# Output-projection matmuls of the next tile, issued in units between the steps of the current tile's norms

### Which function is being tuned?

```python
mix_x = finish_mixer(parts_x, hf_x, hb_x, rows, GRID_W, p)   # ends in: return m @ p['w_out']
x = x + ga1_x * rmsnorm(mix_x, g_post_mix[i])
fx = conv_ffn(rmsnorm(x, g_pre_ffn[i]) * (1.0 + sc2_x) + sh2_x, rows, GRID_W, p)
x = x + ga2_x * rmsnorm(fx, g_post_ffn[i])

def rmsnorm(x, g):
    y = xf * lax.rsqrt(jnp.mean(xf * xf, axis=-1, keepdims=True) + EPS)
    return (y * g).astype(x.dtype)

def conv_ffn(h, rows, cols, p):
    g, u = jnp.split(h @ p['w_up'], 2, axis=-1)
    g = <3x3 depthwise convolution of g over the rows x cols grid> + p['ffn_conv_b']
    return (jax.nn.gelu(g) * u) @ p['w_down']
```

### What was edited?

`do_mix` is split into 16 units for a tile (8 chunks x 2 token pieces), each with a TensorE part (the weight load where it is due, and 8 matmuls) and a ScalarE part (the copy from PSUM). `pump(n)` issues the next n copies and then matmul parts until 5 units are open. After the first `norm_rstd` of a tile, `pump(0)` issues the matmuls of 5 units; after `x1`, `pump(4)` issues 4 copies and more matmuls; a hook in the second `norm_rstd` issues one copy behind each chunk's square and add; `pump(4)` behind that norm issues the last 4 copies, ahead of the activations that write `hf`. The first tile's `do_mix(0)`, and the amount of work, are as before.

```diff
--- before.py
+++ after.py
@@ -709,7 +709,7 @@
         dg_ctr = [0]
         gp_ctr = [0]
 
-        def norm_rstd(src_fn, ntok, reads_fn):
+        def norm_rstd(src_fn, ntok, reads_fn, hook=None):
             subs = [(0, min(512, ntok))] + ([(512, ntok - 512)] if ntok > 512 else [])
             for c in range(8):
                 if c == 0:
@@ -718,6 +718,8 @@
                     sq = sq2[c % 2]
                     act(sq[:, 0:ntok], src_fn(c), AF.Square, reads_fn(c), ["sq2_%d" % (c % 2)])
                     tt("dve", ssum2[:, 0:ntok], ssum2[:, 0:ntok], sq[:, 0:ntok], ALU.add, ["ssum2", "sq2_%d" % (c % 2)], ["ssum2"])
+                if hook is not None:
+                    hook(c)
             for (so, sn) in subs:
                 b = nextbank()
                 mm(ps[b][:, 0:sn], ones, ssum2[:, so:so + sn], True, True, ["ones", "ssum2"], ["ps%d" % b])
@@ -732,27 +734,47 @@
 
         first_mix = [True]
 
-        def do_mix(tl):
+        def mix_units(tl):
             r0, ntok, tok0, subs = geom(tl)
             par = tl % 2
             mtl = sorted({min(3, (tok0 + so) // 512) for so, sn in subs} | {min(3, (tok0 + so + sn - 1) // 512) for so, sn in subs})
+            units = []
             for oc in range(8):
-                wi = wo_ctr[0] % 3
-                wo_ctr[0] += 1
-                extra = (LRUTOK + C1W_OLD) if first_mix[0] else []
-                P.dma("sp", woutb[wi], woutS[oc], reads=["wc_all"], writes=["wo%d" % wi] + extra, slot="wo%d" % wi)
                 for (so, sn) in subs:
-                    b = nextbank()
-                    for k in range(8):
-                        mm(ps[b][:, 0:sn], woutb[wi][:, k * 128:(k + 1) * 128],
-                           m3[:, k, tok0 + so:tok0 + so + sn], k == 0, k == 7, ["wo%d" % wi] + MT(mtl), ["ps%d" % b])
-                    extra2 = []
-                    if oc == 0 and so == 0:
-                        extra2 = ["f%d_%d" % (par, q) for q in range(8)]
-                        if first_mix[0] or tl == 1:
-                            extra2 = extra2 + ["sg%d_%d" % (p_, i) for p_ in range(2) for i in range(2)] + ["t12%d_%d" % (p_, i) for p_ in range(2) for i in range(2)] + HY_OLD
-                    first_mix[0] = False
-                    act(mix3s[par][:, oc, so:so + sn], ps[b][:, 0:sn], AF.Identity, ["ps%d" % b], ["mix%d_%d" % (par, oc)] + extra2)
+                    st_ = {}
+
+                    def pe_fn(oc=oc, so=so, sn=sn, st_=st_):
+                        if so == 0:
+                            wi = wo_ctr[0] % 3
+                            wo_ctr[0] += 1
+                            extra = (LRUTOK + C1W_OLD) if first_mix[0] else []
+                            P.dma("sp", woutb[wi], woutS[oc], reads=["wc_all"], writes=["wo%d" % wi] + extra, slot="wo%d" % wi)
+                            wo_cur[0] = wi
+                        wi = wo_cur[0]
+                        b = nextbank()
+                        st_["b"] = b
+                        for k in range(8):
+                            mm(ps[b][:, 0:sn], woutb[wi][:, k * 128:(k + 1) * 128],
+                               m3[:, k, tok0 + so:tok0 + so + sn], k == 0, k == 7, ["wo%d" % wi] + MT(mtl), ["ps%d" % b])
+
+                    def act_fn(oc=oc, so=so, sn=sn, st_=st_):
+                        b = st_["b"]
+                        extra2 = []
+                        if oc == 0 and so == 0:
+                            extra2 = ["f%d_%d" % (par, q) for q in range(8)]
+                            if first_mix[0] or tl == 1:
+                                extra2 = extra2 + ["sg%d_%d" % (p_, i) for p_ in range(2) for i in range(2)] + ["t12%d_%d" % (p_, i) for p_ in range(2) for i in range(2)] + HY_OLD
+                        first_mix[0] = False
+                        act(mix3s[par][:, oc, so:so + sn], ps[b][:, 0:sn], AF.Identity, ["ps%d" % b], ["mix%d_%d" % (par, oc)] + extra2)
+                    units.append((pe_fn, act_fn))
+            return units
+
+        wo_cur = [0]
+
+        def do_mix(tl):
+            for pe_fn, act_fn in mix_units(tl):
+                pe_fn()
+                act_fn()
 
         do_mix(0)
         for tl in range(4):
@@ -770,19 +792,36 @@
                 P.dma("sp", xt13[:, c, 0:ntok], xT3[:, c, tok0:tok0 + ntok], writes=["xt1_%d" % c, "x1_%d" % c] + (extra if c == 0 else []),
                       slot="xt1_%d" % c)
             norm_rstd(lambda c: mix3[:, c, 0:ntok], ntok, lambda c: [MIXT(c)])
-            if tl + 1 < 4:
-                do_mix(tl + 1)
+            pend = mix_units(tl + 1) if tl + 1 < 4 else []
+            pend_pe = [u[0] for u in pend]
+            pend_act = [u[1] for u in pend]
+            inflight = [0]
+
+            def pump(nact):
+                for _ in range(nact):
+                    if pend_act:
+                        pend_act.pop(0)()
+                        inflight[0] -= 1
+                while pend_pe and inflight[0] < 5:
+                    pend_pe.pop(0)()
+                    inflight[0] += 1
+
+            pump(0)
             for c in range(8):
                 tm = tm2[c % 2]
                 tt("dve", tm[:, 0:ntok], mix3[:, c, 0:ntok], rstd2[:, 0:ntok], ALU.mult, [MIXT(c), "rstd2"], ["tm2_%d" % (c % 2)])
                 stt(xt13[:, c, 0:ntok], tm[:, 0:ntok], GG1[:, c:c + 1], xt13[:, c, 0:ntok], ALU.mult, ALU.add,
                     ["tm2_%d" % (c % 2), "der", "xt1_%d" % c], ["x1_%d" % c])
-            norm_rstd(lambda c: xt13[:, c, 0:ntok], ntok, lambda c: ["x1_%d" % c])
+            pump(4)
+            norm_rstd(lambda c: xt13[:, c, 0:ntok], ntok, lambda c: ["x1_%d" % c], hook=lambda c: pump(1))
+            pump(4)
             for c in range(8):
                 tm = tm2[c % 2]
                 tt("dve", tm[:, 0:ntok], xt13[:, c, 0:ntok], rstd2[:, 0:ntok], ALU.mult, ["x1_%d" % c, "rstd2"], ["tm2_%d" % (c % 2)])
                 act(hf3[:, c, 0:ntok], tm[:, 0:ntok], AF.Identity, ["tm2_%d" % (c % 2), "der", "modfm"], ["hf%d" % c],
                     bias=MOD(3, c, 0), scale=A2[:, c:c + 1])
+            while pend_act or pend_pe:
+                pump(1)
             HF = ["hf%d" % c for c in range(8)]
             if tl == 3:
                 for gi in range(4):
```

### What did one profiled run look like?

How to read it: one execution, slowest core, us unless ns; L and a number is a source line. 1 busy time by engine, 2 the same in 40 slices (tenths; PEclk the granted TensorE clock), 3 DMA queues, 4 the chain that set the end, 5 groups by cost and what they waited for, 6 DMA issues and landing times.

```text
span 2132.3 us, 21495 instructions; the slowest of 8 cores (2114.0 to 2132.3 us)
## 1 busy us (share of the span) xinstructions
PE 1402.2 (66%) x6418; PEld 612.7 (29%) x6418; DVE 1228.2 (58%) x1486; ACT 835.3 (39%) x1246; POOL 69.7 (3%) x155
## 2 busy tenths in 40 slices
PE   4764675456666567999767764577654876727665
PEld 0113232113222223444333322233222432313222
DVE  0232457846665564323259963499735898269962
ACT  0235221058878882111244322444224432244321
POOL 0000111010100001000000000000000000000000
PEclk9885898778887779999979887699886998859987
DMA  8750343243441003221323313232124221233212
GB/s 256 255 177 1 48 62 50 39 69 59 69 77 34 10 1 60 40 40 20 99 74 99 120 41 110 106 99 80 66 95 146 81 98 50 89 123 99 95 63 99
DMA packets 51249, 175.94 MB, mean 83 GB/s; under 512 B 5312, under 2 KB 6720, under 8 KB 49088
## 3 DMA queue, kind: packets, MB, share of 16 engines
q1 hardware_dynamic: 39312, 137.34, 19.4%
q0 software_dynamic: 11824, 37.23, 11.5%
HBM read 203.38 MB, written 29.36 MB: 109 GB/s over the span
## 4 chain that ended last, share of the span: by engine, by line
PE 35%; issue 26%; DVE 18%; ACT 12%; DMA 5%; SPq 1%; DVEq 1%; ACTq 0%; POOL 0%; POOLq 0%
PE ps L228 35%; ACT arena L236 11%; DVE arena L248 9%; DVE arena L239 9%; DMA arena<-wmod 2%; ACT L236 1%; DMA arena<-win 1%; DMA arena<-woutS 1%; DMA arena<-wdnS 1%; SPq L98 1%; DVEq L132 1%; DVE arena L580 1%; DVE arena L603 0%; ACTq L132 0%; POOL arena L251 0%
## 5 line engine op out<-in xcount | busy, mean ns | idle before, releaser
L228 PE MATMUL ps<-arena 128*128 128x512 bf16 (+5 forms) x6418 | 1402.2, 381 | 706.8 <-DVE arena L239 424.6
L228 PEld LDWEIGHTS ps<-arena 128*128 128x128 bf16 (+2 forms) x6418 | 612.7, 107 | 1495.4 <-issue 994.7
L239 DVE TENSOR_TENSOR arena<-arena 128x512 f32<-128x512 f32 (+10 forms) x375 | 406.1, 1100 | 620.9 <-ACT arena L236 601.7
L248 DVE SCALAR_TENSOR_TENSOR arena<-arena 128x512 f32<-128x512 f32 (+3 forms) x851 | 605.6, 779 | 94.0 <-ACT arena L236 84.4
L236 ACT ACTIVATE arena<-ps 128x512 f32<-128x512 f32 (+5 forms) x494 | 242.6, 499 | 837.4 <-PE ps L228 821.6
L236 ACT ACTIVATE arena<-arena 128x512 f32<-128x512 f32 (+9 forms) x468 | 394.7, 861 | 226.2 <-DVE arena L248 137.2
L236 ACT ACTIVATE arena<-ps,arena 128x512 f32<-128x512 f32 (+2 forms) x232 | 133.9, 666 | 165.1 <-PE ps L228 164.6
L239 DVE TENSOR_TENSOR arena<-ps,arena 128x512 f32<-128x512 f32 x64 | 44.3, 692 | 152.0 <-ACT arena L236 152.0
L236 ACT ACT_TABLE_LOAD x52 | 66.7, 1283 | 47.7 <-PE ps L228 17.1
L239 DVE TENSOR_TENSOR arena<-arena,ps 128x512 bf16<-128x512 f32 x128 | 81.4, 680 | 3.3 <-ACT arena L236 1.9
L251 POOL MEMSET arena<- 128x32 f32 (+16 forms) x44 | 14.2, 332 | 1218.1 <-DVE arena L248 760.7
(11 more groups left out here) (8 smaller groups left out, 4.9 us busy)
## 6 DMA issues: line engine op xcount, KB each, us to landing
arena<-wupS SPq DMA_DIRECT2D x96, 512.0 KB, 3.8
arena<-wmod SPq DMA_DIRECT2D x12, 2048.0 KB, 13.2
arena<-wdnS SPq DMA_DIRECT2D x32, 768.0 KB, 4.5
wupS<-wup POOLq DMA_DIRECT2D x24, 512.0 KB, 17.0
arena<-win POOLq DMA_DIRECT2D x40, 256.0 KB, 5.4
arena<-xT SPq DMA_DIRECT2D x4, 2048.0 KB, 17.4
arena<-woutS SPq DMA_DIRECT2D x32, 256.0 KB, 3.8
outT<-arena SPq DMA_DIRECT2D x4, 2048.0 KB, 7.8
```

What stands on the lines that cost most here:

```text
L228: P.op("pe", lambda e: e.matmul(out, lhsT, rhs, start=start, stop=stop), reads, writes)
L239: P.op(eng, lambda e: e.tensor_tensor(out=out, in0=in0, in1=in1, op=op), reads, writes)
L248: P.op("dve", lambda e: e.scalar_tensor_tensor(out=out, in0=in0, scalar=scalar, in1=in1, op0=op0, op1=op1), reads, writes)
```

### How fast was the old version?

| | before |
|---|---|
| two timed runs | 2134.45 and 2223.2 us (median 2178.83) |
| the profiled execution | 2133.81 us |
| its span on the slowest core | 2132.3 us |
| spans of the 8 cores | 2114.0 to 2132.3 us |
| busy: PE, DVE, ACT (slowest core) | 1402.2, 1228.2, 835.3 us |
| chain that ended last: PE, issue, DVE, ACT, DMA | 35%, 26%, 18%, 12%, 5% |
| mean granted TensorE clock, core 3 | 0.834 |

### What did the forecast say?

Between tiles the second norm's chain bounds, delayed by ScalarE's 16 copies, then by TensorE's 16 units before the ones matmul. Gains of 3.5, 8 and 8 us, summed as 20, take 2134 to 2114 us, range 2098 to 2135.

### Faster or slower?

The kernel now needs 1.3% less time.

| | before | after |
|---|---|---|
| median of the timed runs | 2138.04 us (6 runs) | 2109.47 us (7 runs) |
| median without the disturbed executions | 2135.67 us (4 runs) | 2109.24 us (6 runs) |
| the profiled execution | 2133.81 us | 2110.3 us |
| its span on the slowest core (core 3 both times) | 2132.3 us | 2108.8 us |
| median of the 8 cores' spans | 2125.3 us | 2102.5 us |

The ratio after to before is 0.9874, with a 95% interval of 0.9859 to 0.9889: 1.3% faster, beyond the uncertainty.

A forecast was written before the change was run, and what follows sets the result against it.

The forecast's parts named there:

- The wait can't vanish: Second norm, third tile: VectorE's wait shrinks but stays, as squares and copies share ScalarE and the ones matmul follows 16 units.
- two limits that stay: Third tile: ScalarE's eight chunks at about 1.25 us end near 1630; TensorE's 16 units hold the ones matmul until about 1631.5.
- the first four copies: Third tile, ahead of the second norm's squares: done about 1619.9, 0.7 us before VectorE is free, so squares can start.
- The size of each tile: Net gain at each boundary: first tile 3.5 us (at most 5.2), second and third about 8 each, fourth none.
- 9 us gained up to the ones matmul: Third tile, second norm: the ones matmul starts at about 1631.5 instead of 1640.8, 9 us gained before any giveback.
- 20 us: Whole kernel: the sum of the tiles' net gains, taken from the profiled 2134 us to give 2114, 0.9%.
- 0.8 us given back per tile: Ahead of hf: the last four copies take 1.82 us where ScalarE idled only 1.02, so 0.8 is lost.
- The way in which it could have ended slower: Tile boundaries: slow interleaved matmuls delay the ones matmul, copies before hf add some 2 us each: 2141 us; slower, chance 0.03.
- the first pair's pace: TensorE's interleaved matmuls, in the slower case: about 3.7 us for a pair of units, at a low granted clock.

### Why was the prediction right?

The main cause is ScalarE's program order. In the kernel before, the 16 copies of the next tile's projection stood ahead of the second norm's squares and came at TensorE's pace, so VectorE, and behind it the whole ConvFFN, waited 4.5, 13.9 and 13.0 us in the three tiles (medians over the 8 cores); with four copies ahead and the others between the squares it waits 0, 2.4 and 2.5. With 12 of the 16 put back ahead of the squares, and TensorE's order untouched, the kernel took 2126.02 us, against 2109.47 changed and 2138.04 before, and the wait was back at 9.1 and 8.3 us in the second and third tile. TensorE's order is the same before and after; no matmul was moved against another. Nor is the gain a better fed TensorE: its pass over a tile's 128 matmuls took 19.6 and 18.1 us before in the second and third tile, and 19.9 and 18.6 after (medians).

The Trainium skill, "TensorE: Matmul & The Clock Gate" (the table at its head, engine queue depth), calls ScalarE's queue a strict FIFO. The trace agrees: before, on core 3 in the third tile, the first chunk of `x1` was made by 1608.1 us, and its square, behind the copies, began at 1632.3.

Point by point:

- **The wait can't vanish: right in the second and third tile; in the first it did vanish.** The prediction named two limits that stay. The first, that squares and copies share ScalarE, shows as 0.4 and 0.1 us of slower adds. The second, that the ones matmul still stands behind all 16 units, is the one that counts: in both tiles and on all 8 cores it starts right behind the last unit, 1.6 to 3.0 us after the last add. The wait of 2.4 and 2.5 us that is left ahead of the first add is for the first four copies, which the prediction took to be done 0.7 us before VectorE is free; as the ones matmul starts later still, it costs nothing.
- **The size of each tile: right on the median core, too low on the slowest.** The prediction had net gains of 3.5, 8 and 8 us, 19.5, written as 20. Over the 8 cores the medians are 4.6, 8.5 and 8.8, 21.9 in all. On core 3, the core that the prediction read, they are 5.2, 12.2 and 11.3 us (the stretches of 36.8, 49.3 and 46.2 became 31.6, 37.1 and 34.9), and 4.9 us of that is spent because core 3 came to its first product of `x1` that much later, at 1076.0 instead of 1071.1.
- **9 us gained up to the ones matmul: a little high on the median core, too low on core 3.** The prediction had the ones matmul start at TensorE's end of the 16 units as before, 25.3 us behind the first product of `x1` (1606.2 to 1631.5). It starts 27.1 and 25.9 us behind it in the second and third tile (medians), against 35.4 and 34.5 before, so 8.3 and 8.5 are gained; on core 3 it is 12.0 and 11.1. TensorE's timeline on core 3 in the third tile, three rows before and one after (its 132 are the 128 matmuls and the four of the ones matmul, without a gap):

```profile
1612.45 10.61 PE L228 MATMUL ps<-arena 128*128 128x512 bf16 x64 [7.81 <-DMA arena<-woutS]
1623.65 8.00 PE L228 MATMUL ps<-arena 128*128 128x512 bf16 x64 [0.59 <-ACT arena L236]
1640.85 2.47 PE L228 MATMUL ps<-arena 128*128 128x512 f32 x4 [9.20 <-DVE arena L239]
...
1601.83 18.73 PE L228 MATMUL ps<-arena 128*128 128x512 bf16 x132 [7.70 <-DMA arena<-woutS]
```

  TensorE's pass over the 128 matmuls took 19.2 us there before, and 17.6 after (to 1619.4). The windows of that pass and of the ones matmul before, core 3 (length, then busy us and count of PE, PEld, DVE, ACT and POOL, then the granted clock, the share of the DMA engines and GB/s; PEld is TensorE's weight load):

```profile
1612.40:1617.00 4.60, 4.55 (x18) 1.88 (x19) 4.08 (x7) 0.74 (x2) 0.00 (x0) 0.50 0.02 6
1617.00:1623.60 6.60, 6.06 (x47) 2.98 (x45) 3.29 (x5) 2.33 (x6) 0.00 (x0) 0.94 0.33 86
1623.60:1631.70 8.10, 8.00 (x64) 4.12 (x64) 0.00 (x0) 2.87 (x8) 0.00 (x0) 1.00 0.76 242
1640.85:1643.40 2.55, 2.47 (x4) 1.14 (x4) 0.00 (x0) 0.41 (x1) 0.00 (x0) 0.50 0.00 0
```

The same windows after, core 3:

```profile
1601.80:1606.00 4.20, 4.17 (x20) 1.74 (x21) 3.68 (x6) 0.60 (x1) 0.00 (x0) 0.65 0.04 16
1606.00:1612.00 6.00, 5.88 (x49) 3.01 (x47) 5.12 (x7) 4.23 (x10) 0.00 (x0) 1.00 0.44 131
1612.00:1619.40 7.40, 7.40 (x63) 3.94 (x62) 4.45 (x6) 4.67 (x11) 0.00 (x0) 1.00 0.73 230
1619.40:1620.60 1.20, 1.15 (x4) 0.48 (x3) 0.00 (x0) 0.17 (x1) 0.00 (x0) 1.00 1.00 410
```

  The pass starts behind some 8 us of idle TensorE in both. Before, the granted clock was at its lower level (0.50, so 1.2 GHz) for the first 4.6 us and still below the upper one (0.94) in the next window; after, it is 0.65 over the first 4.2 us and at the upper level (1.00, so 2.4 GHz) from there on, and a stop of 0.6 us in mid-pass is missing. In the second tile, TensorE's first weights came 2.4 us earlier in its wait (7.5 against 9.9 us). Why the clock rose and the weights came earlier in this execution is not settled by these runs, and it is no gain of the change: over the 8 cores the pass is no shorter after than before (medians 18.6 against 18.1 us in the third tile, 19.9 against 19.6 in the second), and cores 0, 4 and 7 keep 2.8 to 4.1 us of wait in both tiles where core 3 keeps 1.2 and 0.4.
- **A term that the prediction left out: the ones matmul itself, 1.1 us.** Before, TensorE came to it from 9.2 us of idle, at a granted clock of 0.50, and its four matmuls took 2.47 us. After, they follow the pass at 1.00 and take 1.30 us in the second tile and 1.33 in the third, on every core. On the median core this makes up the sum: 8.3 and 8.5 us up to the ones matmul, 1.1 to 1.2 in it, less 0.8 and 0.7 given back, against the 8.5 and 8.8 by which the stretches fell.
- **From 20 us to the measured 26.4: nearly half of the rest is the starting point.** The medians that compare like with like, 2135.67 and 2109.24 us, are 26.4 apart. The prediction subtracted from the profiled execution of before, 2133.81 us, which was 1.9 below its median; the profiled execution after was 1.1 above its own. Profile to profile the kernel gained 23.5 us, so 2.9 of the 6.4 too little is run to run, and the other 3.5 is what the kernel gave beyond the forecast within one pair of profiles. On the median core the ones matmul's 1.1 us and the first tile's 4.6 instead of 3.5 more than make up for what the 9 us had too much.
- **0.8 us given back per tile by the last four copies ahead of `hf`: right in size.** The products for `hf` grew by 0.6, 0.8 and 0.7 us; with those copies put behind `hf` they fell again by 0.3, 0.6 and 0.7, so in the first two tiles a part is not these copies', and the one run of that kernel, 2110.17 us, was no faster.
- **The way in which it could have ended slower did not come.** It was that TensorE, waiting for copies that wait for squares, keeps the first pair's pace. With two pairs of copies ahead of the squares it stayed fed: on core 3 in the third tile the clock was 1.00 from 1606 on and the matmuls filled 5.88 of 6.00 us. That the danger is real shows with all squares first: the kernel took 2133.98 us, and TensorE stood still for 11.94, 3.49 and 4.50 us after 8 units on the slowest core.

The Trainium skill, "PSUM — Partial Sum Buffer" (Specifications (TRN2)), gives 8 banks per partition. The trace agrees: with all squares ahead of the first copy TensorE stopped after 64 matmuls, which is 8 units of one bank each.

### What carries over to other kernels?

Where an engine takes its work in order, look for short urgent instructions (here squares of 0.74 us) behind instructions that wait for another engine (here copies at TensorE's pace), and compare the programs' orders engine by engine: here one queue's order alone had changed, which told where to look. Don't move all of the waiting work to the back, though: it frees buffers for its producer. Four copies ahead gave 2109.47 us, twelve 2126.02, none 2133.98. Then ask which limit is next: here it is the ones matmul behind TensorE's 16 units, and moving it ahead of the last of them was not tried. And size a term by the median over the cores, not by the slowest core of one execution.

### What was not expected of the hardware?

- The cores reach the last stage far apart: in the profile before, the first product of `x1` stands at 1061.8 us on core 0 and at 1076.6 on core 1, with the same program. The four cores that came latest are the four slowest in the profile before, and again, though they are not the same four, in the profile after. So a gain read on the slowest core carries some 5 us of chance (core 3 came at 1071.1 before and at 1076.0 after).
- The first tile, where before the change VectorE waited least (4.5 us), lost most with all squares first: its stretch was 40.6 us against 31.4, because TensorE had no wait for weights there, filled its 8 banks while `x1` was still being made, and stood for 11.94 us on the slowest core.
